# GpSimd makes the low parts of two weight chunks in one operation

## The diff under test

In `low_parts` GpSimd takes two neighbouring slots of the ring at once: it waits until the high part of the second chunk is there, and one subtraction over 2 x 512 columns makes the low parts of both, after which `lo_ready` rises by 2. The first load slots, the start-up chunks and the chunks of line 486 keep their single operations. Nothing else is changed.

```diff
             def low_parts(c0, i):
 
-                for k in range(2 * RAWC):
-
-                    pool.wait_ge(hi_ready, i * (2 * RAWC) + (c0 + k + 1))
-                    pool.tensor_tensor(wlo[:, k % RING], raw[:, k // RAWC, k % RAWC],
-                                       whi[:, k % RING].bitcast(F32), ALU.subtract).then_inc(lo_ready, 1)
+                for k in range(0, 2 * RAWC, 2):
+
+                    pool.wait_ge(hi_ready, i * (2 * RAWC) + (c0 + k + 2))
+                    two, of_row = slice(k % RING, k % RING + 2), slice(k % RAWC, k % RAWC + 2)
+                    pool.tensor_tensor(wlo[:, two], raw[:, k // RAWC, of_row],
+                                       whi[:, two].bitcast(F32), ALU.subtract).then_inc(lo_ready, 2)
```

## What the kernel has to compute

```python
h = rms_norm(x, attn_norm)
z = h @ w_in
q_lat, kv_lat, k_rope_raw, g_mla, u_lru, g_lru, m_mla, m_lru = split(z)
y_mla = mla_branch(q_lat, kv_lat, k_rope_raw, g_mla, ...)   # q_lat @ w_q_b, kv_lat @ w_kv_b,
                                                             # 16 heads of attention, then @ w_o
y_lru = rglru_branch(u_lru, g_lru, ...)                      # conv, sigmoid gates, a recurrence over
                                                             # the 512 positions, then @ w_o
merged = sigmoid(m_mla) * y_mla + sigmoid(m_lru) * y_lru
x = x + merged @ w_out
ple_gate = sigmoid(rms_norm(x, ple_norm) @ w_ple_gate)
x = x + (p @ w_ple) * ple_gate
return rms_norm(x, final_norm)
```

## Baseline

| | |
|---|---|
| time, median of 3 runs (lowest, highest) | 1970.73 us (1969.18, 1971.01) |
| the profiled execution: time, span | 1971.11 us, 1969.4 us |
| busy TensorE matmul, VectorE, ScalarE, GpSimd | 1944.9 us (99%), 1061.1 (54%), 791.8 (40%), 632.7 (32%) |
| granted TensorE clock, mean | 0.997 of full speed |
| `wlo` operations at line 429 (128 x 512) | 416, 565.1 us busy, 1363 ns mean, 1292 ns median, 2262 ns longest |
| TensorE's waits for line 429 | 1 time, 0.3 us |
| ScalarE's `whi` operations at line 517 | 480, 631 ns mean |

### Profiler output for the unedited kernel

One profiled execution on the slowest core, in us unless ns is written; L12 is line 12 of the kernel. 1 busy time (PEld: TensorE's weight loads), 2 busy tenths in 40 slices (PEclk: granted clock), 3 DMA queues, 4 the chain that ended last, 5 costly groups with the idle time before them and its releaser, 6 DMA issues.

```text
span 1969.4 us, 27783 instructions
## 1 busy us (share of the span) xinstructions
PE 1944.9 (99%) x10762; PEld 1702.0 (86%) x10762; DVE 1061.1 (54%) x1561; ACT 791.8 (40%) x1274; POOL 632.7 (32%) x486
## 2 busy tenths in 40 slices
PE   8999999999999999999999999999999999999997
PEld 7889999999999888888888888888888888888885
DVE  5867778888884374477756557751011330112344
ACT  6434444444443456446345555422222222333323
POOL 3000000000002454455652323354444454444543
PEclk9999999999999999999999999999999999999999
DMA  7344444545444334334352333343333343225232
GB/s 269 128 118 129 130 135 123 140 124 142 120 139 161 109 127 149 107 110 142 97 150 86 129 107 139 125 186 128 106 128 128 128 171 107 87 86 214 86 107 107
DMA packets 211031, 256.25 MB, mean 130 GB/s; under 512 B 20797, under 2 KB 144357, under 8 KB 203621
## 3 DMA queue, kind: packets, MB, share of 16 engines
q1 hardware_dynamic: 195936, 185.11, 30.6%
q10 hardware_dynamic: 14981, 69.56, 9.4%
HBM read 218.45 MB, written 33.55 MB: 128 GB/s over the span
## 4 chain that ended last, share of the span: by engine, by line
issue 59%; PE 18%; POOL 18%; DVE 3%; ACT 1%; POOLq 1%; DMA 0%; DVEq 0%; ACTq 0%
PE ps L1659 18%; POOL wlo L429 18%; POOLq L428 0%; DVE xc L1331 0%; DVE xraw L1133 0%; DVE ii L1330 0%; DVE gg L1334 0%; DMA praw<-in_p 0%; PE ps L1721 0%; DVE tmp L1363 0%; DVE nrm L1131 0%; ACT whi L517 0%; POOLq L492 0%; DVE x L1598 0%; DVE nrm L1132 0%
## 5 line engine op out<-in xcount | busy, mean ns | idle before, releaser
L429 POOL TENSOR_TENSOR wlo<-raw,whi 128x512 fp32r<-128x512 f32 x416 | 565.1, 1363 | 1259.2 <-ACT whi L517 1258.3
L517 ACT ACTIVATE whi<-raw 128x512 fp32r<-128x512 f32 x480 | 299.4, 631 | 778.5 <-PE ps L1659 723.3
L1659 PE MATMUL ps<-hhi,whi 128*128 128x512 f32 x640 | 249.7, 390 | 0.3 <-POOL wlo L429 0.3
L1659 PE MATMUL ps<-hhi,wlo 128*128 128x512 f32 x640 | 249.1, 389 | 0.0
L1659 PE MATMUL ps<-hlo,whi 128*128 128x512 f32 x640 | 249.0, 389 | 0.0
L1784 PE MATMUL ps<-shi,cut 128*128 128x256 f32 x768 | 217.4, 283 | 0.0
L1783 PE MATMUL ps<-slo,cut 128*128 128x256 f32 x768 | 217.4, 283 | 0.0
L1782 PE MATMUL ps<-shi,cut 128*128 128x256 f32 x768 | 217.4, 283 | 0.0
L640 ACT ACTIVATE cut<-wblock 128x768 fp32r<-128x768 f32 x96 | 81.2, 845 | 270.9 <-PE ps L1784 270.5
L1784 PE MATMUL ps<-hhi,cut 128*128 128x256 f32 x576 | 163.1, 283 | 0.0
L1783 PE MATMUL ps<-hlo,cut 128*128 128x256 f32 x576 | 163.1, 283 | 0.0
(11 more groups left out here) (292 smaller groups left out, 4158.4 us busy)
## 6 DMA issues: line engine op xcount, KB each, us to landing
wblock<-in_w_in SPq DMA_DIRECT2D x384, 128.0 KB, 2.5
raw<-in_w_in SPq DMA_DIRECT2D x40, 1024.0 KB, 5.0
raw<-in_w_o_lru SPq DMA_DIRECT2D x16, 1024.0 KB, 5.0
raw<-in_w_o_mla SPq DMA_DIRECT2D x16, 1024.0 KB, 5.0
raw<-in_w_out SPq DMA_DIRECT2D x16, 1024.0 KB, 4.9
raw<-in_w_ple_gate SPq DMA_DIRECT2D x16, 1024.0 KB, 4.9
gate_scr<-stage ACTq DMA_DIRECT2D x16, 512.0 KB, 3.5
raw<-in_w_kv_b SPq DMA_DIRECT2D x32, 256.0 KB, 3.9
```

The source lines that it names most:

```text
L429: pool.tensor_tensor(wlo[:, k % RING], raw[:, k // RAWC, k % RAWC], whi[:, k % RING].bitcast(F32), ALU.subtract).then_inc(lo_ready, 1)
L517: act.activation(whi[:, c % RING], raw[:, c // RAWC % 2, c % RAWC], ACT.Copy).then_inc(hi_ready, 1)
L1659: return pe.matmul(o, l, r, start=start, stop=stop)
```

## On the chip

The kernel now needs 1.1% more time.

The changed kernel takes 1992.05 us, median of 4 runs (1990.21 to 1993.81), against 1970.13 us for the kernel before in the same comparison: a ratio of 1.0110, 95% interval 1.0098 to 1.0122. It is slower by 1.1%. The profiled execution, the slowest of the four, has a span of 1992.1 us and a mean granted clock of 0.994, where the one before had 0.997.

A forecast was written before the change was run, and what follows sets the result against it. TensorE, busy for 99% of the span, was taken to bound the kernel. Stalls of about 8 us (recurrence), 1.6 and about 1 (loop starts) and four times 0.7 (attention) made about 13 us: 1984 us, range 1976 to 1991.

The forecast's parts named there:

- the mechanism: In each pair, the first chunk waits for the second chunk's high part and the wide operation, so the change only costs.
- The recurrence: Four sets: ScalarE makes the decays between a pair's two high parts; TensorE stalls 1.9 us each, about 8 us in all.
- The first loop's first chunk: At the first loop's start TensorE started right behind the first low part; the pair ends later, costing 1.6 us.
- The second loop's first chunk: At the second loop's start, the same late first pair as at the first loop, costing about 1 us.
- Attention's value chunks: In attention the third value chunk waits for the fourth: ready near 1102.7, wanted near 1102.0, four times 0.7 us.
- everywhere else the pair is covered: Steady state: a pair ends 3.5 us after its second slot is freed, TensorE wants it 5.4 us after; no stall.
- The operation's duration: GpSimd's wide operation over two chunks was put at 2.6 us, since two singles back to back took 2.61.
- The route to no slowdown: If the wide operation takes 1.6 us, nearly all stalls vanish: 1973 us; chance of a time within 0.2%: 0.13.

## Review

### Why the prediction was wrong

The prediction said slower, 1984 us with a range up to 1991; it is slower, 1992.05. The direction and the mechanism held, the sum was too small.

The main cause of the measured outcome: an operation over two chunks can't start before the second chunk's high part is there, and it delivers the first low part only at its end. At a few pairs this is later than TensorE, which sets the time, wants the first chunk. The changed kernel shows eleven such waits, 14.8 us in all, and three stretches of half clock behind them, 4.4 us. With sixteen of the 208 pairs made single again the kernel took 1970.27 us, the time before (ratio 0.9998, 0.9989 to 1.0008), so no loss that shows beyond this interval lies elsewhere.

- The recurrence, put at about 8 us for four sets: right. ScalarE makes an even chunk's high part, then 6 us of exponentials and squares, then the odd chunk's. The same matmuls show 7.85 us of added delay. With only the recurrence's pairs single again these waits were gone.
- The first loop's first chunk, put at 1.6 us: right, 1.7 us.
- The second loop's first chunk, put at 1 us: 0.3 us. It varies with how long ScalarE is idle before the first high part there: 4.11 us in the changed kernel; with the first loop's first pair, one in the output products and the last made single again it was 4.69 us, and the delay 0.8 us.
- Attention's value chunks, put at 2.8 us for four groups: 3.8 us, of which the four waits are 2.5 us. These four terms come to about 13.6 us together, against a sum of about 13, the last two by luck, since their errors of 0.7 and 1.0 us go opposite ways. What the sum lacked made it too small: the two places and the clock that follow here are 8.6 us.
- The claim that everywhere else the pair is covered, since TensorE wants it 5.4 us after its second slot is free and it is ready after 3.5 us: this step failed. It was worked out from the steady pace, and the places where ScalarE is held up were sought only in the recurrence, in attention and at the two loops' starts. It left out the output products, where ScalarE waits for VectorE between an even chunk's high part and the odd one's (6.15 us idle), 2.1 us; and the tail, where TensorE changes its order and takes only three matmuls from each of the last four chunks for the first token tile, so that it wants the third of them 1.36 us after the first and not 5.4, 2.1 us.
- A term missing altogether: TensorE's clock. The granted clock fell to 1.2 GHz for 3.4 us behind each of the three longest waits, 1.6, 1.6 and 1.2 us. With these three pairs (the first loop's first, the one in the output products, the last) single again the kernel took 1981.20 us, 10.85 us less, while the three waits alone are 5.9 us of it; no half clock was left there. This term varies: with only the recurrence's pairs single again the kernel took 1979.96 us, and in its trace only one of three such waits was followed by half clock.
- The operation's duration, put at 2.6 us: 2.40 us (median), a little better than two singles.
- The route to no slowdown, a wide operation of 1.6 us, didn't exist: 1024 columns take 2.40 us. Width does matter, though. With single operations that wait for the pair's second high part the kernel took 1975.61 us: the wait alone is 5.0 us of the loss, the later first low part and what follows from it the other 17.

### What to carry to other kernels

Merging two small operations of an engine that isn't the bottleneck saves that engine's time, which nobody waits for, and couples the first half to the slower of two inputs and to the end of the whole. Before merging, look for every place where the engine that makes the inputs does something long between the two, and where the consumer takes the pair faster than at its steady pace: starts, tails and changes of order. A stall of the bottleneck engine can cost more than its length.

### What the runs showed of the hardware

- TensorE's half clock behind short idle times. Before, and with sixteen pairs single, the granted clock was full from the first chunk loop to TensorE's last matmul. In the chunk loops of the changed kernel the clock was halved behind idle times of 2.04, 1.84 and 1.86 us, and not behind the eight of 1.70 us and less; with the recurrence's pairs single, idle times of 1.90 and 1.86 us were followed by full clock and another of 1.86 us by half. At the program's start, where no chunk had changed, an idle time of 2.51 us was followed by half clock in the kernel before and in the changed one, and by full clock with the recurrence's pairs single; one of 2.26 us in the changed kernel was followed by full clock too. Whether it comes is thus not set by the idle time alone. The mean granted clock was 0.994 or 0.995 in all four runs of the changed kernel and 0.996 to 0.998 in eighteen of the kernel before, so the loss of clock isn't an oddity of the one profiled execution. The Trainium skill ("TensorE: Matmul & The Clock Gate", Part 1) says that the chip's watch on the engine runs freely, so that the change of clock falls differently from run to run; these rows agree with that, and no run here tests it by itself.
- GpSimd's subtraction of 512 columns took 1.292 us (median), of 1024 columns 2.398 us: about 1.11 us for each 512 columns and 0.19 us for the instruction (2 x 1.292 - 2.398). The Trainium skill ("GPSIMD Engine Reference", 3.1) gives 4497 ns for an addition of 2048 columns and names the dispatch as a cost for each instruction; by the two durations here, 2048 columns would take 4.61 us, an estimate, within 3% of it.
